# One recurrence, its state decayed by a matrix product inside the accumulation bank

### What does this kernel compute?

```python
def step(state, inp):
    r_t, w_t, k_t, v_t, a_t, b_t = inp
    sa = jnp.einsum('bhvk,bhk->bhv', state, a_t)
    state = (state * w_t[:, :, None, :]
             + sa[..., None] * b_t[:, :, None, :]
             + v_t[..., None] * k_t[:, :, None, :])
    y_t = jnp.einsum('bhvk,bhk->bhv', state, r_t)
    return state, y_t

s0 = jnp.zeros((B, H, N, N), f32)
_, y = lax.scan(step, s0, (tm(r_h), tm(heads(decay)), tm(k_h), tm(v_h), tm(-kk), tm(kk * a_h)))
```

### What does the change do?

The decay of the state becomes a third product in the `kv` bank: a diagonal 128x128 matrix `DECAY` (the unit matrix scaled by the chunk's decay) times `ST`. ScalarE writes that matrix for the next chunk behind its copy of `ys`, into one of two buffers in a part of the `H` area. VectorE's two updates of 64x64 become one of 128x128: bank times `head_ones`, which is 1 in the two diagonal blocks and 0 elsewhere. The loads that later fill `H` wait for the last `kv` product.

```diff
+        DECAY = [H_AREA[:, 7680:7808], H_AREA[:, 7808:7936]]
...
                     b = for_rw.open("rwkv", "kv", c, n)
                     pe.wait_ge(*for_rw.free("rwkv", "kv", c, n))
-                    E.matmul(b[:, 0:P], KN[rows, tc], VN_R[rows, tc], start=True, stop=False)
+                    pe.wait_ge(*done("rwkv", "decay", c, n))
+                    E.matmul(b[:, 0:P], DECAY[n % 2], ST, start=True, stop=False)
+                    E.matmul(b[:, 0:P], KN[rows, tc], VN_R[rows, tc], start=False, stop=False)
                     pe.wait_ge(*done("ev", "rwkv", "us", c, n))
                     E.matmul(b[:, 0:P], BN[rows, tc], ui[rows, :], start=False, stop=True).then_inc(
...
+        def act_decay(c, n):
+            if n > 1:
+                act.wait_ge(*done("rwkv", "kv", c, n - 2))
+            S.activation(DECAY[n % 2], ident[:, :], ACT.Copy, scale=WC[:, n:n + 1]).then_inc(
+                *rw.act.mark("rwkv", "decay", c, n))
+
         def act_chunks(c, grp):
             YN = tile_pairs(MIX[:, c, :])
+            if grp == 0:
+                act.wait_ge(*done("rwkv", "ops", c))
+                act_decay(c, 0)
...
                     S.activation(YN[rows, t, :], for_rw.bank("rwkv", "ys", c, n)[rows, 0:P], ACT.Copy).then_inc(
                         *rw.act.mark("ev", "rwkv", "ys", c, n))
+                    if n < 2 * NT - 1:
+                        act_decay(c, n + 1)
                     yield
...
                     dve.wait_ge(*done("rwkv", "kv", c, n))
-                    for h in range(2):
-                        pr = slice(h * 64, h * 64 + 64)
-                        V.scalar_tensor_tensor(ST[pr, pr], ST[pr, pr], WC[pr, n:n + 1],
-                                               for_rw.bank("rwkv", "kv", c, n)[pr, pr], ALU.mult, ALU.add).then_inc(
-                                                   *rw.dve.mark("ev", "rwkv", "kv", c, n))
+                    V.tensor_tensor(ST, for_rw.bank("rwkv", "kv", c, n)[:, 0:P], head_ones[:, :], ALU.mult).then_inc(
+                        *rw.dve.mark("ev", "rwkv", "kv", c, n))
...
+            sp.wait_ge(*done("rwkv", "kv", 3, 2 * NT - 1))
             for t in range(NT):
                 Y.dma_start(H[:, t, :], T["x"][0, t * P:(t + 1) * P, :]).then_inc(*s_again[t].mark("h_again", t, by=16))
```

### What did one profiled run look like?

One profiled execution on the slowest core, in us unless ns is written; L12 is line 12 of the kernel. 1 busy time (PEld: TensorE's weight loads), 2 busy tenths in 40 slices (PEclk: granted clock), 3 DMA queues, 4 the chain that ended last, 5 costly groups with the idle time before them and its releaser, 6 DMA issues.

```text
span 4210.7 us, 59547 instructions
## 1 busy us (share of the span) xinstructions
PE 4006.2 (95%) x26336; PEld 3208.5 (76%) x26336; DVE 1709.0 (41%) x2680; ACT 1303.2 (31%) x2185; POOL 1176.3 (28%) x613
## 2 busy tenths in 40 slices
PE   8899999999999999999999889999999999999998
PEld 4757575766998997676667777697888988888887
DVE  2545454523240248762105462232186432323353
ACT  3232323222232144562112353112275312121133
POOL 1102020202114356661222101233102522233354
PEclk9999999999999999999999999999999999999999
DMA  3101010003011121100111001121100211111111
GB/s 90 32 2 32 2 32 2 17 16 112 31 41 50 41 81 41 29 27 30 35 45 50 31 1 43 48 81 33 51 1 21 71 50 51 50 50 51 48 43 41
DMA packets 164978, 168.70 MB, mean 40 GB/s; under 512 B 8176, under 2 KB 152432, under 8 KB 164720
## 3 DMA queue, kind: packets, MB, share of 16 engines
q1 hardware_dynamic: 164720, 164.89, 12.3%
HBM read 156.48 MB, written 8.39 MB: 39 GB/s over the span
## 4 chain that ended last, share of the span: by engine, by line
PE 80%; DVE 9%; ACT 5%; POOL 3%; issue 3%; DMA 0%; POOLq 0%; SPq 0%; DVEq 0%; ACTq 0%
PE pair L632 15%; PE pair L634 15%; PE pair L633 15%; PE pair L597 9%; PE pair L620 3%; PE pair L1109 3%; PE pair L608 2%; PE pair L587 1%; PE pair L1124 1%; PE pair L1314 1%; PE pair L782 1%; POOL H L3413 1%; PE pair L1284 1%; PE pair L1164 1%; ACT BIG L2041 1%
## 5 line engine op out<-in xcount | busy, mean ns | idle before, releaser
L632 PE MATMUL pair<-XT_r,W_r 128*128 128x512 f32 x1744 | 700.2, 401 | 8.2 <-ACT BIG L1989 1.9
L633 PE MATMUL pair<-BIG_r,W_r 128*128 128x512 f32 x1624 | 632.5, 389 | 0.0
L3355 POOL TENSOR_TENSOR W_r<-W,W_r 128x2048 fp32r<-128x2048 f32 (+1 forms) x74 | 309.2, 4179 | 749.3 <-ACT W_r L1452 749.3
L634 PE MATMUL pair<-XT_r,W_r 128*128 128x512 f32 x1232 | 480.4, 390 | 0.0
L632 PE MATMUL pair<-W_r,BIG_r 128*128 128x256 f32 (+1 forms) x1280 | 418.0, 327 | 1.4 <-DVE MIX_r L2723 0.4
L597 PE MATMUL pair<-XT,W 128*128 128x512 f32 x928 | 405.5, 596 | 3.2 <-POOL MIX L3228 2.2
L632 PEld LDWEIGHTS pair<-XT_r,W_r 128*128 128x128 f32 x1744 | 327.7, 188 | 88.5 <-issue 14.2
L634 PE MATMUL pair<-W_r,BIG_r 128*128 128x256 f32 (+1 forms) x1152 | 380.4, 330 | 0.0
L633 PEld LDWEIGHTS pair<-BIG_r,W_r 128*128 128x128 f32 x1624 | 305.2, 188 | 72.0 <-issue 10.3
L597 PEld LDWEIGHTS pair<-XT,W 128*128 128x128 f32 x928 | 175.1, 191 | 220.1 <-issue 218.6
L634 PE MATMUL pair<-W_r,MIX_r 128*128 128x256 f32 x960 | 271.6, 283 | 0.0
(11 more groups left out here) (425 smaller groups left out, 7694.9 us busy)
## 6 DMA issues: line engine op xcount, KB each, us to landing
W<-w_in SPq DMA_DIRECT2D x29, 1024.0 KB, 5.5
W<-w_in_e SPq DMA_DIRECT2D x33, 512.0 KB, 6.5
MIX<-w_up SPq DMA_DIRECT2D x15, 1024.0 KB, 5.3
MIX<-w_down SPq DMA_DIRECT2D x15, 1024.0 KB, 4.9
W<-w_in_o SPq DMA_DIRECT2D x12, 1024.0 KB, 5.1
W<-w_in SPq DMA_DIRECT2D x17, 512.0 KB, 4.2
H<-x SPq DMA_DIRECT2D x16, 512.0 KB, 9.5
W<-w_out SPq DMA_DIRECT2D x7, 1024.0 KB, 4.9
```

The costliest lines, as they stand in the source:

```text
L632: E.matmul(b[:, 0:n], lh, rh, start=k == ks[0], stop=False)
L633: E.matmul(b[:, 0:n], lh, rl, start=False, stop=False)
L634: mm = E.matmul(b[:, 0:n], ll, rh, start=False, stop=k == ks[-1])
L3355: G.tensor_tensor(WLO[k % 2][:, 0:n], WSTAGE[k % 2][:, 0:n], WHI[k % 2][:, 0:n], ALU.subtract).then_inc(*s_split.mark("split", k))
```

### How long did it take before?

| | before |
| --- | --- |
| time, median of 3 runs | 4223.43 us (4215.27 to 4224.22) |
| time of the profiled execution | 4212.46 us |
| span of the profiled execution | 4210.7 us |
| TensorE busy in the span | 4006.2 us (95%) |
| VectorE busy | 1709.0 us (41%) |
| ScalarE busy | 1303.2 us (31%) |
| first and last state update (L2651) | 186.2 us and 897.1 us |
| matmul records of lines L842 and L844 | 128 each |

### Did it help?

The kernel needs nearly the same time, 0.22% more.

The changed kernel takes 4227.58 us (median of 17 runs, 4221.76 to 4234.43); the kernel before, run beside it, 4219.2 us (17 runs, 4208.9 to 4226.27). The ratio is 1.0022, 95% interval 1.0015 to 1.0028: slower by 0.22%, some 8 to 9 us. The predicted range, 4209 to 4231 us, holds the time. The kernel is slower clear of the noise, which the prediction did not forecast; whether by more than 0.2%, the interval leaves open.

What follows compares the result with a forecast made beforehand. From about 186 to 897 us TensorE's fixed order, nearly always busy, was taken as the bound, the chain showing where filler lacked. 8.8 us added less 8.4 gained gave +0.4 us: 4220 us, 8 in 10 between 4209 and 4231.

Steps and rivals of the forecast that it cites:

- a state that is ready sooner: VectorE's state update: state ready 0.30 us sooner, counting in 28 of 64 steps where TensorE waited, 8.4 us gained.
- the added product: On TensorE ahead of the wait for `ui`: 0.22 us each, free in 24 steps, 40 left, 8.8 us added.
- the side that got the least chance: Whole kernel slower by over 0.2%: chance 0.15, against 0.60 within 0.2% and 0.25 faster.
- 28 steps in which TensorE waited for the state: 28 of 64 steps, 26.2 us in all, 0.94 us a time, long enough to take the whole 0.30 us.
- 24 in which it waited for `ui`: 24 steps where TensorE idled 0.49 us a time before `ui`; the product was to fill that gap.
- The update itself: On VectorE: two updates take 0.59 us, one of a 128x128 tile with a bank as input 0.29 us.
- ScalarE's copies: 64 copies of about 0.3 us, each written a chunk ahead on an engine 31% busy, given no price.
- gaps ahead of `ui`: TensorE's idle time before `ui`, 0.49 us in 24 steps, which the product fills because it needs no `ui`.
- The slower case that the prediction named: Sooner state only brings TensorE sooner to its next wait, gaps don't swallow the product: full 14 us stand, 4237 us.

### Why was the prediction wrong?

The prediction forecast no change, 4220 us: 8.4 us gained by a state that is ready sooner against 8.8 us for the added product. The kernel came out 0.22% slower (ratio 1.0022, 1.0015 to 1.0028), inside the range given but on the side that got the least chance. Two terms of the sum were mis-sized: the product cost more and the state gained less. That the time still fell into the range is luck, since the range left TensorE's clock out, and the clock gave some 6 us back.

**The main cause is the decay product's time on TensorE.** Put alone into the kernel before, as a product whose result is thrown away, it gives a ratio of 1.0021, the whole of the loss. Compared at equal granted clock (by a straight line through the times and mean clocks of 129 executions) it costs 18.1 us in place of the 8.8 us forecast. VectorE's single update alone gains 2.7 us in place of 8.4, and the whole change costs 16.2 us.

**The product's price was taken from the wrong neighbours.** The prediction read 0.22 us off two products of 128 rows, one behind the other. In three of every 16 steps (1, 4 and 7) the decay product stands between the banded attention's products of 64 rows and the `KN` product of 64 rows. There, in steps 1 and 4, a step grew by 0.61 us: the product's weights weren't loaded while the products ahead of it ran, and those of `KN` not while it ran. With a 64-row product in the same place the step grew by 0.22 us, and with the 128-row one moved behind the step's other 128-row products also by 0.22 us.

What stands ahead decides in the other steps too. Behind products of 128 rows by 128 columns the 128-row product cost no more than the 64-row one (0.22 and 0.18 us both), and behind products of yet another shape 0.20 us more. At equal clock the 64-row product cost 11.6 us in all and the 128-row one 18.1 us, so some 6.5 us go to the changes of shape; the single steps that can be compared (1, 2, 4, 7 and 12 of each pair of heads) add up to 4 x 1.57 = 6.3 us. It isn't the rows alone: cut into its two blocks of 64 rows by 64 columns the decay product cost as much as before (4229.33 us, step 1 0.56 us), but behind other 64 by 64 products no more than the 64-row one (0.10 us both). The Trainium skill, in "TensorEngine Tiling (Array Packing)", section Key Properties, has the rule: changing the tiling mode, rows by columns, drains TensorE. It gives no time for it; the traces agree, with 0.33 us of idle weight loading ahead of the product and a surplus of some 0.15 to 0.2 us for each change that it adds, blocks of 64 by 64 counting as another mode beside 64 by 128.

**The two waits were counted double.** The prediction read 28 steps in which TensorE waited for the state and 24 in which it waited for `ui`. These rows add up two engines that the profile keeps apart, the weight load and the product behind it, and where both stood still the same wait is in the row twice. Who waited for the state's update (L2651 before; times in us, count):

```profile
  PEld pair L833: 14.7, 16
  PE pair L833: 11.5, 12
```

And TensorE's weight loads alone, then its products alone, ahead of `BN` (L844 before):

```profile
  DVE BIG L2644: 7.6, 16
```

```profile
  DVE BIG L2644: 4.2, 8
```

So in 12 steps the product was held up, 3 of each pair of heads. (The load's other four waits, 0.33 us each ahead of step 13, stand unchanged in the changed kernel, where the profile blames no engine: the products ahead there have another shape.) The gain is 12 x 0.25 to 0.30 = 3.0 to 3.6 us, not 8.4: with VectorE's single update alone, of the steps that can be compared just 7, 10 and 13 of the 16 (0 to 15) of each pair of heads got shorter, by 0.25 us each. For `ui` the load's own count is 16 steps and not 24, and of the steps that can be compared the added product is free in 5, 10, 13 and 14. With 16 such steps, 12 for the state and the price left at 0.22 us, the sum would have been 48 x 0.22 - 12 x 0.28 = +7.2 us; with the 6.5 us for the changes of shape, +13.7 us, which would have put slower first.

**What held.** The update itself went from 0.59 to 0.29 us. ScalarE's copies took 0.39 us each where about 0.3 was judged, and they and the wait for them cost nothing: alone, 4218.70 us against 4217.88, ratio 1.0000. The product does vanish in gaps ahead of `ui`. The slower case that the prediction named, 4237 us with 64 products at 0.22 us in full and no gain, is near what equal clock shows, 4219 + 16 = 4235 us, but not by that working: some steps swallowed the product, and others paid more than 0.22 us.

**What wasn't priced is TensorE's clock.** The changed kernel ran at a mean granted clock of 0.9838, the kernel before at 0.9821 (in runs made beside the experiments), worth 1.7 x 3.4 = 6 us by the line. As far as those runs speak for the ones beside the changed kernel, which have no clock on record, that is most of why 16 us of work show as 8 to 9 us of time. What set the clock is still open, see below.

### What carries over to other kernels?

Price an added TensorE product from a row in which its neighbours have the shapes, in rows and in columns, that they have in its new place. Then count the changes of shape that it adds: with two of them it cost 0.61 us here and not 0.22. Where a row of waits adds the weight load and the product, read each engine alone before multiplying anything by a count: 28 waits for the state were 12 steps that could gain. And when the times of one kernel spread more than the effect that is looked for, compare single steps of the fixed program order in two traces, or runs at the same mean clock, before a median is believed.

### What did the runs show of the hardware?

The granted clock moved the time of one kernel by as much as the whole change costs at equal clock, 16 us. The same kernel, the one with a second `ys` product, took 4210.9 us at a mean clock of 0.986 and 4227.0 us at 0.982. The time is lost in short stretches at 1.2 GHz in place of 2.4. The chunk loop of the third pair of heads in two parts, steps 0 to 7 and steps 8 to 14, of which the second is the one with the long waits of TensorE (stretch, its length, busy time and count of each engine, granted clock, DMA share, GB/s); the kernel before:

```profile
604.40:648.20 43.80, 40.48 (x771) 35.05 (x769) 26.09 (x62) 16.53 (x38) 8.71 (x11) 1.00 0.01 2
648.20:678.90 30.70, 25.92 (x190) 21.55 (x191) 17.17 (x47) 12.51 (x30) 0.59 (x4) 0.78 0.01 1
```

With the 128-row product alone:

```profile
612.00:659.90 47.90, 45.06 (x787) 38.50 (x785) 26.38 (x62) 16.51 (x38) 8.76 (x11) 0.96 0.01 2
659.90:686.40 26.50, 21.70 (x205) 17.71 (x206) 17.10 (x47) 12.03 (x30) 0.58 (x4) 1.00 0.00 1
```

With VectorE's single update alone:

```profile
616.30:662.90 46.60, 43.54 (x770) 37.63 (x768) 24.33 (x53) 16.51 (x38) 8.72 (x11) 0.93 0.01 2
662.90:693.00 30.10, 25.78 (x191) 21.47 (x192) 15.62 (x40) 12.56 (x30) 0.58 (x4) 0.77 0.01 2
```

With the 64-row product alone:

```profile
608.70:656.80 48.10, 45.26 (x787) 39.52 (x785) 26.18 (x62) 16.51 (x38) 8.77 (x11) 0.93 0.01 2
656.80:688.60 31.80, 27.36 (x205) 23.23 (x206) 17.30 (x47) 12.47 (x30) 0.59 (x4) 0.79 0.00 1
```

In the second part, the kernel with one more 128-row product per step is through in 26.50 us at full clock, and the kernel before, with less work, needs 30.70 us at 0.78. It is tempting to say that the added product fills the gaps in which the clock falls. The 64-row product fills the same gaps, though, and its clock was 0.79 there and 0.9810 over its runs, under that of the kernel before. So which edits raise the clock, and why, is not settled by these runs; that it decides between 4211 and 4227 us for one kernel is.
